# Ends of the two expert stages: residual added by identity products into the last scatter's banks, sums copied out by ScalarE

## The diff under test

In the last pair of each layer, pieces 0 and 1 (tile 0) are still added to `X` by VectorE. For pieces 2 to 5 (tiles 1 and 2) TensorE leaves the scatter's bank open and adds the residual by a float32 product of the identity with `X`; ScalarE copies the finished sum from PSUM back into `X`, in the order 2, 4, 3, 5. VectorE no longer waits for all six pieces before the norm: `moments(t)` waits for the two of its tile. The rounded part of retention's first weights is written in two instructions of half the width with a semaphore of their own (`rin_high`), for which `first_unit` waits line by line.

```diff
@@ high_part(act, d) @@
+            if d == NIN:
+                for k in (slice(0, KC // 2), slice(KC // 2, KC)):
+                    act.activation(rounded(key)[:, k], weights(key)[:, k], ACT.Copy).then_inc(rin_high, 1)
+                return
@@ low_part(dve, d) @@
-            dve.wait_ge(high_ready, whole_parts(d) + KC // 2)
             if d == NIN:
+                dve.wait_ge(rin_high, 2)
...
@@ experts_pe: scatter @@
-            def scatter(q, key_p, tiles=range(6)):
+            def scatter(q, key_p, tiles=range(6), last=True):
...
-                    pe.matmul(bank[b][0:r, :], to, single(yslow[:, half]), start=False, stop=True).then_inc(bank_full[b], 1)
+                    ended = pe.matmul(bank[b][0:r, :], to, single(yslow[:, half]), start=False, stop=last)
+                    if last:
+                        ended.then_inc(bank_full[b], 1)
@@ experts_pe: after the last pair @@
-            for h in range(2):
-                nemptied(lambda x, h=h: ("down", L, x, h), NPAIR - 1)
-                scatter(NPAIR, lambda x: x - 1, range(h, 6, 2))
+            def with_row(j):
+                t, h = j // 2, j % 2
+                r = ROWS[t]
+                wait_emptied(pe, "scatter", L, NPAIR - 2, j)
+                pe.matmul(bank[j][0:r, :], C["ident"][0:r, 0:r], X[0:r, t, h * 512:(h + 1) * 512],
+                          start=False, stop=True).then_inc(bank_full[j], 1)
+
+            nemptied(lambda x: ("down", L, x, 0), NPAIR - 1)
+            scatter(NPAIR, lambda x: x - 1, (0,))
+            scatter(NPAIR, lambda x: x - 1, (2, 4), last=False)
+            with_row(2)
+            nemptied(lambda x: ("down", L, x, 1), NPAIR - 1)
+            scatter(NPAIR, lambda x: x - 1, (1,))
+            scatter(NPAIR, lambda x: x - 1, (3, 5), last=False)
+            for j in (4, 3, 5):
+                with_row(j)
@@ tensor: retention's first product @@
-            pe.wait_ge(high_ready, NIN - 1 + KC // 2)
             pe.wait_ge(x_high, 6 + 2)
-            first_unit(0, [(0, 0)], start=True)
+            first_unit(0, [(0, 0)], start=True, lines=lambda i: pe.wait_ge(rin_high, i // 2 + 1))
@@ experts_act: after the last pair @@
             pair(NPAIR - 1)
+            for j in (2, 4, 3, 5):
+                ps = wait_full(act, "scatter", L, NPAIR - 1, j)
+                t, h = j // 2, j % 2
+                act.activation(X[0:ROWS[t], t, h * 512:(h + 1) * 512], ps[0:ROWS[t], :], ACT.Copy)\
+                   .then_inc(freed(("scatter", L, NPAIR - 1, j)), 1)
@@ experts_dve: last pair, and after it @@
-                    add_rows(lambda x: x - 1, NPAIR, (2, 4, 1, 3, 5))
+                    add_rows(lambda x: x - 1, NPAIR, (1,))
...
-            rows_added()
@@ norm: moments(t) @@
                     if k:
+                        for h in range(2):
+                            wait_emptied(dve, "scatter", L, NPAIR - 1, 2 * t + h)
                         dve.bn_stats(bnst[0:r, t, 0:6], X[0:r, t, 0:512])
```

More of the change, by code:

```diff
@@ L561, in build @@
         second_in = [sem(f"second_in{i}") for i in range(KC // 2)]
-        second_high, second_low, rin_low = sem("second_high"), sem("second_low"), sem("rin_low")
+        second_high, second_low, rin_high, rin_low = sem("second_high"), sem("second_low"), sem("rin_high"), sem("rin_low")
         router_in, gain_in, pages_in = sem("router_in"), sem("gain_in"), sem("pages_in")
@@ L680, in whole_parts @@
         def whole_parts(d):
-            return d - (d > 2)
+            return d - (d > 2) - (d > NIN)
         def lows_ready(n):
@@ L715, in low_part @@
                 return
+            dve.wait_ge(high_ready, whole_parts(d) + KC // 2)
             dve.tensor_tensor(single(weights(key)), weights(key), rounded(key), ALU.subtract).then_inc(low_ready, 1)
```

## The program it belongs to

```python
h = silu(einsum('nd,edf->nef', xt, w_gate)) * einsum('nd,edf->nef', xt, w_up)
m = einsum('nef,efd->nd', h * gate[:, :, None], w_down)      # mixture of experts
x = layer_norm(DEEPNORM_ALPHA * x + m, ln_gain, ln_bias)     # end of a layer
# next (layer 1): q, k, v, g = split(x @ w_in)               # retention's input product
```

## The kernel as it stood

| | |
|---|---|
| time of the profiled execution | 1137.17 us, span of its instructions 1135.5 us |
| TensorE (PE), weight load (PEld) | 1081.4 us (95%), 633.2 us (56%) |
| VectorE (DVE), ScalarE (ACT) | 569.9 us (50%), 329.8 us (29%) |
| DMA | 319.72 MB, mean 282 GB/s |
| chain that ended last, by engine | PE 84%, DVE 7%, DMA 5%, ACT 2% |
| end of layer 0's expert stage | about 512 to 533 us |
| end of layer 1's expert stage | about 1109 us to the end |

### Profiler output for the unedited kernel

How to read it: one execution, slowest core, us unless ns; L and a number is a source line. 1 busy time by engine, 2 the same in 40 slices (tenths; PEclk the granted TensorE clock), 3 DMA queues, 4 the chain that set the end, 5 groups by cost and what they waited for, 6 DMA issues and landing times.

```text
span 1135.5 us, 14387 instructions
## 1 busy us (share of the span) xinstructions
PE 1081.4 (95%) x5514; PEld 633.2 (56%) x5514; DVE 569.9 (50%) x1086; ACT 329.8 (29%) x535; POOL 42.6 (4%) x77
## 2 busy tenths in 40 slices
PE   7999999999999999998999999999999899999992
PEld 6877656645443434335888855555786443434330
DVE  6777586646223323229785346648748223233226
ACT  5335256414111111114444323316514111111111
POOL 1300000000000000000000001111000000000000
PEclk9999999999999999999999999999999999999996
DMA  9524281957499999993433478996548699999961
GB/s 326 163 90 171 108 304 70 374 209 285 188 429 403 431 428 428 428 409 125 148 128 103 143 259 303 367 338 265 202 179 334 267 428 379 431 427 431 427 290 47
DMA packets 62890, 319.72 MB, mean 282 GB/s; under 512 B 5026, under 2 KB 5058, under 8 KB 50418
## 3 DMA queue, kind: packets, MB, share of 16 engines
q1 hardware_dynamic: 54386, 288.93, 64.0%
q0 software_dynamic: 8160, 28.80, 6.9%
q10 hardware_dynamic: 288, 1.23, 0.3%
HBM read 296.05 MB, written 22.89 MB: 281 GB/s over the span
## 4 chain that ended last, share of the span: by engine, by line
PE 84%; DVE 7%; DMA 5%; ACT 2%; issue 1%; POOL 0%; SPq 0%; DVEq 0%; ACTq 0%; POOLq 0%
PE bank L1183 30%; PE bank L1015 18%; PE bank L1044 9%; DMA ring<-in_w_exp_up 4%; PE bank L975 4%; PE bank L1516 3%; PE bank L1250 2%; PE bank L987 2%; PE bank L988 1%; PE bank L1506 1%; PE bank L1533 1%; PE bank L1319 1%; PE bank L1418 1%; PE bank L1404 1%; PE bank L1145 1%
## 5 line engine op out<-in xcount | busy, mean ns | idle before, releaser
L1183 PE MATMUL bank<-ring_parts,XTt_parts 128*128 128x512 f32 x576 | 179.1, 396 | 2.0 <-DVE ring_parts L2253 0.9
L1183 PE MATMUL bank<-ring_parts 128*128 128x512 f32 x576 | 178.7, 392 | 1.0 <-DVE ring_parts L2246 1.0
L1015 PE MATMUL bank<-ring,XTt 128*64 128x512 f32 x768 | 168.7, 593 | 2.5 <-DMA ring<-in_w_exp_up 2.5
L1183 PEld LDWEIGHTS bank<-ring_parts,XTt_parts 128*128 128x128 f32 x576 | 105.9, 188 | 32.0 <-issue 9.6
L1183 PEld LDWEIGHTS bank<-ring_parts 128*128 128x128 f32 x576 | 107.2, 188 | 25.4 <-issue 2.2
L1044 PE MATMUL bank<-ring,arena 128*64 128x512 f32 x512 | 115.1, 602 | 1.8 <-DMA ring<-in_w_exp_down 1.8
L1015 PEld LDWEIGHTS bank<-ring,XTt 128*64 128x64 f32 x768 | 55.4, 137 | 109.3 <-issue 107.8
L2072 DVE TENSOR_TENSOR arena<-XTt,bank 128x512 f32<-128x512 f32 x16 | 17.3, 1081 | 194.8 <-PE bank L1015 194.8
L716 DVE TENSOR_TENSOR ring_parts<-ring,ring_parts 128x4096 fp32r<-128x4096 f32 x20 | 88.4, 4419 | 22.8 <-ACT ring_parts L700 22.8
L700 ACT ACTIVATE ring_parts<-ring 128x4096 fp32r<-128x4096 f32 (+1 forms) x29 | 84.4, 2913 | 13.1 <-DMA ring<-in_w_in_ret 6.7
L1685 ACT ACTIVATE arena<-bank 128x512 f32<-128x512 f32 (+6 forms) x116 | 53.5, 489 | 90.1 <-PE bank L1183 48.5
(11 more groups left out here) (262 smaller groups left out, 1278.6 us busy)
## 6 DMA issues: line engine op xcount, KB each, us to landing
ring<-in_w_exp_down SPq DMA_DIRECT2D x32, 2048.0 KB, 14.0
ring<-in_w_exp_up SPq DMA_DIRECT2D x32, 2048.0 KB, 15.0
ring<-in_w_exp_gate SPq DMA_DIRECT2D x16, 2048.0 KB, 14.4
arena<-in_w_exp_gate SPq DMA_DIRECT2D x16, 2048.0 KB, 19.9
ring<-in_w_in_ret SPq DMA_DIRECT2D x12, 2048.0 KB, 9.5
ring<-in_state_ret SPq DMA_DIRECT2D x16, 1024.0 KB, 6.7
out_state_s<-ring POOLq DMA_DIRECT2D x16, 1024.0 KB, 5.9
ring<-in_w_in_attn SPq DMA_DIRECT2D x5, 2048.0 KB, 8.4
```

The costliest lines, as they stand in the source:

```text
L1015: last = pe.matmul(ps[64 * j:64 * j + 64, :], xs[:, k, x0:x0 + 64], w[:, k, :], start=(k == 0), stop=(k == KC - 1))
L1183: last = pe.matmul(ps[:, 0:width], x(t, a, k), w[c][:, k, 0:width], **at)
```

## Timing with the edit

The edit hardly moved the run time (+0.42%).

The kernel with the change took 1144.56 us (median of 11 runs, 1140.42 to 1148.37), the kernel before 1138.72 us in 11 runs beside it: a ratio of 1.0042, 95% interval 1.0022 to 1.0061. By the ratio it is slower by about 4.8 us (0.0042 of 1138.7); the two medians lie 5.8 us apart. The profiled execution took 1140.97 us, with a span of 1139.3 us. Measured again later, the change gave a ratio of 1.0032 (1.0005 to 1.0058).

A forecast was written before the change was run, and what follows sets the result against it. The prediction took VectorE to bound both layers' ends, from the last scatter through its additions and the norm. Layer 0 loses 3.1 us, layer 1 gains 1.2: 1138.7 + 3.1 - 1.2 = 1140.6 us, range 1138.0 to 1143.0.

The forecast's parts named there:

- the place and the mechanism: Layer 0: ScalarE's rounding, table load and root follow the copies, ending at 523.4 us; VectorE waits, going on 3.1 us late.
- the rounding in two parts: Layer 0, retention's weights: splitting the 3.61 us rounding doesn't help, because the root still comes behind both parts.
- VectorE's head start: Both layers: with four of five late additions gone from VectorE, the first statistics can start about 1.5 us earlier.
- slower by over 0.3%: Whole kernel: the outcome of a loss beyond 0.3%, chance 0.18, against 0.76 within 0.3% and 0.06 faster.
- the price of an identity product: TensorE, both layers: each of the four added identity products takes 5.31/12 = 0.44 us.
- The term: The 0.44 us put on each identity product added to TensorE, in both layers.
- the last copy: Layer 0, ScalarE: the last of four copies, of about 0.57 us each, ends at about 518.2 us.
- the gain: Layer 1: 1.2 us remain of the 1.5, since piece 3 is copied about 0.3 us after tile 1's statistics could begin.
- the sum: Whole kernel: 1138.7 + 3.1 (layer 0's loss) - 1.2 (layer 1's gain) = 1140.6 us.
- the mis-sized terms: Layer 0's loss of 3.1 us and layer 1's gain of 1.2 us, reckoned with identity products of 0.44 us.
- the clock as the way to clearly slower: Layer 0: warming products end some 2.5 us before the late transposes; a TensorE clock drop adds 3 to 4 us, making 1144.

## Looking back

### Why the prediction had the way right and the size wrong

**The cause.** The change is slower because in layer 0 it puts the copies of the sums on ScalarE ahead of the rounding of retention's weights, the table load and tile 0's square root, and each copy waits for a float32 identity product of about 1 us. The reciprocal of tile 0 came 12.90 us after the last scatter began, for 8.18 before, and VectorE idled 6.17 us at it. Of these 4.72 us, 3.11 are the identity products (with them left out the reciprocal stood at 9.79) and 1.61 what the place of the copies costs without them. With the new end in layer 1 alone nothing was lost (1.0000, 0.9981 to 1.0020); in layer 0 alone the whole loss was there (1.0038, 1.0017 to 1.0059); with only the root moved ahead of the rounding 1.0017 was left (0.9998 to 1.0036) and the reciprocal stood at 9.31.

**Right: the place and the mechanism.** The prediction said that in layer 0 the rounding, the table and the root would end behind the copies, that VectorE would wait there, and that the rounding in two parts would not help. All three are in the traces. VectorE's head start was forecast at 1.5 us and measured at 1.42. Even so, what happened, slower by over 0.3%, was given a chance of 0.18.

**Wrong: the price of an identity product.** The step was "5.31/12 = 0.44 us each", from a row marked x12 of warming products, the fillers that keep TensorE busy during the norm. That row holds six products: a float32 product stands in the trace as two instruction records. In the changed kernel one product of 128 rows took 0.86 us of the chain, and three late ones 3.12 us together, 1.04 each. The Trainium skill ("FP8 and Floating Point Precision", TensorE Precision Notes) says that true fp32 takes four passes through the array; an estimate from that page, with one pass put at the 0.23 us of a scatter product of the same shape, is 4 x 0.23 = 0.92 us, and the trace agrees roughly with its 0.86 us. The kernel before had the same evidence: with two records to a product its six warming products come to 5.31/6 = 0.89 us each.

The term goes into both layers. In layer 0 the last copy was forecast about 6.0 us behind the scatter's start and measured at 7.59, and the reciprocal came 4.72 us late instead of 3.1. With the products left out (the residual of two tiles with them), the last copy ended at 4.48: three late products at the forecast 0.44 us would have been 1.3 us, and they were 3.1.

In layer 1 the gain was forecast at 1.2 us and was nothing (end at 25.97, for 25.92 before), since two late products at 1.04 us instead of 0.44, one of them its own, stand ahead of the copy of piece 3: tile 1's statistics were to wait about 0.3 us for it, waited 1.35 us and started at 6.68 as before. With the measured terms the sum is 1138.7 + 4.7 - 0 = 1143.4 us. The ratio of 1.0042 makes 1143.5 (1141.2 to 1145.7) and the median is 1144.56, so the close agreement is in part luck. The range, up to 1143.0, was drawn round the mis-sized terms.

**Overstated: the clock as the way to clearly slower.** The prediction had TensorE's clock falling while it waits for the late transposes, at 3 to 4 us. It did fall to half, from about 527 to 534 us; but with three more warming products, which kept it up, the time was not shorter (1.0044, 1.0025 to 1.0063). By the start of retention's first transposes it cost 1.0 us in one profile of the change (42.10 us after the scatter began, for 41.10 with the clock up) and nothing in another (41.10), where the chain of waits runs through VectorE's norm.

**Not settled.** Retention's first transposes were 5.0 to 6.0 us late in the two profiles of the change, but layer 1's last scatter began only 2.5 to 4.6 us late, counted from layer 0's. The stretch between those two points varies by about 3 us among profiles of kernels that don't differ there (558.8 to 561.7 us), so what is given back, and where, can't be told. With the root moved ahead of the rounding, 0.0017 of loss was left, which its interval doesn't tell from nothing; the reciprocal was still 1.13 us late there.

**The table.** The table load takes 1.28 us before the root and began right behind the work ahead of it in ScalarE's program: in layer 0 at 522.61 us, 0.02 us after the rounding, in layer 1 at 1120.92, 0.02 us after the last copy. The Trainium skill ("ScalarE: Activation LUTs", What ACT_TABLE_LOAD costs) gives about 1283 ns for the load, as measured here, and about 1380 ns of drain beside it. No such drain shows in this trace: the load began 0.02 us after the rounding's end, and the root 0.01 us after the load's. The Trainium skill ("ScalarE: Activation LUTs", Table sets: the hidden batching unit) says that cheap functions such as copy are in every set. The traces bear it out: with the root moved ahead, the rounding and the copies behind it ran with no further load.

### What to carry to other kernels

Work taken from a busy engine lands in another engine's program order: before moving it, read what stands behind it in that queue and who waits for that, here a root of 0.3 us behind a rounding of 3.7 us. Count instruction records per product before dividing a row by its x-number; a float32 product was two. When a wait is taken away, look at once for the next one and for filler sized to the old wait: moving the root early, ahead of three of the copies, showed no gain (1.0003) while the six warming products held up the transposes; with two or none of them it gave 0.9979 to 0.9990, a likely gain and not a proven one.

### What the runs showed of the hardware

A float32 identity product of 64 rows and 64 columns of weights isn't cheaper than one of 128: with 64, 128 and 64 in turn the three took 3.12 us, with 128, 64 and 64 in turn 2.88, and one of 128 rows by itself 0.86 us.

TensorE's granted clock fell to 0.50 after it had been idle for 2.43 us in the change and for 1.8 us with the early root and no warming products, and stayed there for about 3 to 7 us, at places that differ between executions of one kernel. The length of the last wait doesn't decide alone. With the early root and two warming products the clock fell after waits of 0.74 and 0.79 us; with six, it stayed at 1.00 through waits of 0.74 and 0.78 us.
